# The low parts of the expert weights: two engines by pieces, or VectorE alone by units

### Which function is being tuned?

```python
def moe(h, router_w, router_b, w_gate, w_up, w_down):
    hf = h.reshape(bsz * seq, d)                       # 512 x 1024
    combine = grouped_router(hf, router_w, router_b)   # top 2 of 16 experts
    for e in range(N_EXPERTS):                         # 16
        act = jax.nn.silu(hf @ w_gate[e]) * (hf @ w_up[e])   # 1024 -> 512
        out = out + combine[:, e:e + 1] * (act @ w_down[e])  # 512 -> 1024
```

### Which lines change?

GpSimd makes no low parts in the expert stage: it copies the token numbers (`take`) and issues the gathers. VectorE makes the low parts, one operation for a unit, that is two pieces, and waits for both high parts first. TensorE waits for a unit where it waited for a piece. The mixer stage is as it was. In the order of VectorE, the first low part of the step at the entry stands behind `rows_of_places` and the others stay where the first of their two pieces stood. The helpers `on_pool`, `pool_count` and `dve_count` and their constants go; the diff below leaves out that, and the waits of the last expert, which are changed like the others.

```diff
@@ -481,12 +468,12 @@
                 nc.gpsimd.tensor_tensor(low_of_piece(p), raw_of(p), w_hi[:, p % SLOTS, :].bitcast(F32),
                                         ALU.subtract).then_inc(lo_pool, 1)
 
-            def gather(e, parity, count, before=None):
+            def take(e, parity):
 
                 nc.gpsimd.tensor_copy(tok_now[:, parity:parity + 1], tok_of[:, bass.ds(e, 1)]).then_inc(pool_step, 1)
-                pool.wait_ge(pool_step, count + 2)
-                if before:
-                    before()
+
+            def gather(parity):
+
                 pool.indirect_dma_start(x_rows[:, parity, :], None, h2_dram,
                                         bass.IndirectOffsetOnAxis(ap=tok_now[:, parity:parity + 1], axis=0))\
                     .then_inc(gathered[parity], 16)
...
@@ -518,34 +505,32 @@
             pool.wait_ge(s_h2st, 16 * T)
             pool.wait_ge(s_tok, 1)
             for e in range(2):
-                gather(e, e, e)
-            low(FIRST_MOE_PIECE + 2, FIRST_MOE_PIECE + 3)
-            low(FIRST_MOE_PIECE + 5, FIRST_MOE_PIECE + 6)
+                take(e, e)
+            for e in range(2):
+                pool.wait_ge(pool_step, e + 2)
+                gather(e)
+            pool.wait_ge(gathered[0], 16)
+            take(2, 0)
             pool.wait_ge(s_xrTh, 2)
-            gather(2, 0, 2)
-            for n in (2, 5):
-                low(moe_piece(0, n), moe_piece(0, n) + 1)
-
-            def pool_step_of(i, h, fetch=True):
-
-                def low_of(n):
-                    low(moe_piece(h, n), i * (2 * STEP_PIECES) + (moe_piece(h, n) + 1))
-                low_of(8)
-                low_of(11)
-                if fetch:
-                    pool.wait_ge(s_xrTh, i * 4 + (2 * h + 4))
-                    gather(i * 2 + (3 + h), (1 + h) % 2, i * 2 + (3 + h), lambda: low_of(14))
-                else:
-                    low_of(14)
-                if not (isinstance(i, int) and i == 7):
-                    low_of(17)
+            pool.wait_ge(pool_step, 4)
+            pool.wait_ge(gathered[1], 16)
+            take(3, 1)
+            gather(0)
+
+            def fetch_tokens(i, h):
+
+                pool.wait_ge(s_xrTh, i * 4 + (2 * h + 4))
+                pool.wait_ge(pool_step, i * 2 + (3 + h) + 2)
+                pool.wait_ge(gathered[h], i * 16 + 32)
+                take(i * 2 + (4 + h), h)
+                gather((1 + h) % 2)
 
             with pool.Fori(0, 6) as i:
-                pool_step_of(i, 0)
-                pool_step_of(i, 1)
-            pool_step_of(6, 0)
-            pool_step_of(6, 1, fetch=False)
-            pool_step_of(7, 0, fetch=False)
+                fetch_tokens(i, 0)
+                fetch_tokens(i, 1)
+            pool.wait_ge(s_xrTh, 28)
+            pool.wait_ge(pool_step, E + 1)
+            gather(1)
 
             pool.wait_ge(s_route, 1)
@@ -1024,17 +1009,15 @@
             link(v.scalar_tensor_tensor(out=rt(15), in0=bank[:, 2, 0:T * E], scalar=1.0, in1=mask16[:], op0=ALU.add, op1=ALU.mult))
             link(v.tensor_scalar(rankm[:], rt(15), -1.0, None, ALU.add))
 
+
             def low(p, ready):
-                dve.wait_ge(hi_ready, ready)
-                v.tensor_tensor(low_of_piece(p), raw_of(p), w_hi[:, p % SLOTS, :].bitcast(F32),
-                                ALU.subtract).then_inc(lo_dve, 1)
-
-            def low_static(ns):
-                for n in ns:
-                    if not on_pool(n):
-                        low(FIRST_MOE_PIECE + n, FIRST_MOE_PIECE + n + 1)
-
-            low_static(range(0, 8))
+                dve.wait_ge(hi_ready, ready + 1)
+                u = unit_of(p) % RING
+                v.tensor_tensor(ring_lo[u][:], ring[:, u, :], w_hi[:, p % SLOTS:p % SLOTS + 2, :].bitcast(F32)
+                                .rearrange("p a n -> p (a n)"), ALU.subtract).then_inc(lo_dve, 1)
+
+            for n in range(0, 8, 2):
+                low(FIRST_MOE_PIECE + n, FIRST_MOE_PIECE + n + 1)
 
             def turned_low(count):
                 for half in range(2):
@@ -1064,20 +1047,18 @@
             def dve_step_of(i, h, turn=True, keep=True, stored=True):
 
                 def low_of(n):
-                    m = n % STEP_PIECES
-                    if not on_pool(m):
-                        low(moe_piece(h, n), i * (2 * STEP_PIECES) + (moe_piece(h, n) + 1))
+                    low(moe_piece(h, n), i * (2 * STEP_PIECES) + (moe_piece(h, n) + 1))
                 if keep:
                     keep_outputs((1 + h) % 2, i * (2 * STEP_PIECES) + moe_piece(h, 0), (i * 16 + (16 * h - 16)) if stored else None)
-                for n in range(6, 10):
+                for n in (6, 8):
                     low_of(n)
                 act_low(i * 2 + (h + 1))
-                for n in range(10, 14):
+                for n in (10, 12):
                     low_of(n)
                 if turn:
                     turned_low(i * 4 + (2 * h + 5))
                 gated_act((1 + h) % 2, i * 2 + (h + 2), i * (2 * STEP_PIECES) + (moe_piece(h, 0) + 8))
-                for n in range(14, 18 if turn else 16):
+                for n in (14, 16) if turn else (14,):
                     low_of(n)
                 if not turn:
                     keep_outputs(0, moe_piece(15, 0), 16 * 7)
@@ -1146,16 +1127,15 @@
                 weights_of_choice(n)
             normalise()
             weights_of_experts()
+            rows_of_places()
             low(moe_piece(0, 0), moe_piece(0, 0) + 1)
-            rows_of_places()
-            low(moe_piece(0, 1), moe_piece(0, 1) + 1)
             for n in range(2):
                 rows_of_choice(n)
             overflows_of_any()
             overflows_of_experts()
             turned_low(3)
             gated_act(0, 1, FIRST_MOE_PIECE + 8)
-            for n in (3, 4):
+            for n in (2, 4):
                 low(moe_piece(0, n), moe_piece(0, n) + 1)
             last_picks()
             dve_step_of(0, 0, keep=False)
@@ -1463,15 +1443,10 @@
                     if q % 2 == 0:
                         pe.wait_ge(s_xTlo, tokens - 1 + q // 2)
                     p = moe_piece(h, n) if h >= 0 else FIRST_MOE_PIECE + n
-                    if h >= 0:
-                        if on_pool(n):
-                            pe.wait_ge(lo_pool, i * (2 * POOL_STEP) + (POOL_0 + POOL_STEP * h + pool_count(n + 1)))
-                        else:
-                            pe.wait_ge(lo_dve, i * (2 * DVE_STEP) + (DVE_0 + DVE_STEP * h + dve_count(n + 1)))
-                    elif on_pool(n):
-                        pe.wait_ge(lo_pool, FIRST_MOE_PIECE + pool_count(n + 1))
-                    else:
-                        pe.wait_ge(lo_dve, dve_count(n + 1))
+                    if n % 2 == 0 and h >= 0:
+                        pe.wait_ge(lo_dve, i * (2 * STEP_UNITS) + (4 + STEP_UNITS * h + n // 2 + 1))
+                    elif n % 2 == 0:
+                        pe.wait_ge(lo_dve, n // 2 + 1)
                     for kk in range(2):
                         k = 2 * q + kk
                         m = three(bank[:, first_bank, :], (xT_hi[:, k, :], xT_lo[:, k, :]),
```

More of the change, by code:

```diff
@@ L64, in trunk_kernel @@
     STEP_UNITS, STEP_PIECES = 6, 12
[L66 to L77, removed]
     BASE = -(-nc.sbuf_base // 32) * 32
@@ L1518, in waits @@
                 def waits(k):
[L1519 to L1523, removed]
+                    if k % 2 == 0:
+                        pe.wait_ge(lo_dve, i * (2 * STEP_UNITS) + (4 + STEP_UNITS * h + 4 + k // 2 + 1))
                 out_proj([moe_piece(h, 8 + k) for k in range(4)], waits)
@@ L1541, in last_waits @@
             def last_waits(k):
[L1542 to L1545, removed]
+                if k % 2 == 0:
+                    pe.wait_ge(lo_dve, 4 + STEP_UNITS * 15 + k // 2 + 1)
             out_proj([moe_piece(15, k) for k in range(4)], last_waits)
```

### What did one profiled run look like?

One profiled execution on the slowest core, in us unless ns is written; L12 is line 12 of the kernel. 1 busy time (PEld: TensorE's weight loads), 2 busy tenths in 40 slices (PEclk: granted clock), 3 DMA queues, 4 the chain that ended last, 5 costly groups with the idle time before them and its releaser, 6 DMA issues.

```text
span 594.6 us, 7312 instructions
## 1 busy us (share of the span) xinstructions
PE 537.2 (90%) x2530; PEld 407.2 (68%) x2531; DVE 435.6 (73%) x483; ACT 303.1 (51%) x376; POOL 320.5 (54%) x152
## 2 busy tenths in 40 slices
PE   1789999999987998869989999989999899999974
PEld 0268888875836875437767888778887788887741
DVE  1151204445587329698999999999999999999937
ACT  3165432220142016306766877768777687777502
POOL 0039503370065106272876778777787777886350
PEclk9999999999999999979999999999999999999998
DMA  8999532229899414137889999999999999992084
GB/s 329 415 385 406 217 123 90 74 73 402 305 361 394 167 72 142 72 99 288 285 321 335 395 394 401 401 388 391 395 401 402 382 393 394 401 407 118 36 280 181
DMA packets 64122, 171.11 MB, mean 288 GB/s; under 512 B 4362, under 2 KB 5458, under 8 KB 61028
## 3 DMA queue, kind: packets, MB, share of 16 engines
q1 hardware_dynamic: 56512, 151.04, 67.5%
q0 software_dynamic: 4032, 14.68, 6.5%
q10 hardware_dynamic: 3556, 5.09, 2.4%
HBM read 158.73 MB, written 12.08 MB: 287 GB/s over the span
## 4 chain that ended last, share of the span: by engine, by line
DVE 40%; PE 38%; issue 12%; DMA 5%; ACT 2%; SPq 1%; DVEq 0%; POOL 0%; POOLq 0%; ACTq 0%
DVE ring_lo L1029 24%; PE bank L1314 10%; PE bank L1316 10%; PE bank L1315 10%; DMA ring<-in_w_ada 3%; PE bank L1262 3%; DVE y_rows L1062 3%; DVE xT_lo L1042 2%; DVE h_tok L924 2%; PE bank L1309 1%; DMA y_back<-y_dram,row_of 1%; DVE fT_lo L1047 1%; DVE act L1053 1%; DVE hT_lo L898 1%; PE bank L1277 1%
## 5 line engine op out<-in xcount | busy, mean ns | idle before, releaser
L481 POOL TENSOR_TENSOR ring_lo<-ring,w_hi 128x1024 fp32r<-128x1024 f32 x91 | 252.8, 2791 | 181.1 <-ACT w_hi L591 180.8
L1029 DVE TENSOR_TENSOR ring_lo<-ring,w_hi 128x1024 fp32r<-128x1024 f32 x129 | 242.9, 1931 | 1.2 <-ACT w_hi L591 1.2
L591 ACT ACTIVATE w_hi<-ring 128x1024 fp32r<-128x1024 f32 x220 | 218.7, 1059 | 39.6 <-PE bank L1316 20.6
L1314 PE MATMUL bank<-w_hi,xT_hi 128*128 128x512 f32 x256 | 102.9, 402 | 13.9 <-DVE xT_lo L1042 8.9
L1316 PE MATMUL bank<-ring_lo,xT_hi 128*128 128x512 f32 x256 | 100.8, 394 | 0.0
L1315 PE MATMUL bank<-w_hi,xT_lo 128*128 128x512 f32 x256 | 100.5, 393 | 0.0
L1314 PEld LDWEIGHTS bank<-w_hi,xT_hi 128*128 128x128 f32 x256 | 48.6, 190 | 27.0 <-DVE xT_lo L1042 9.2
L1316 PEld LDWEIGHTS bank<-ring_lo,xT_hi 128*128 128x128 f32 x256 | 48.5, 189 | 10.5
L1315 PEld LDWEIGHTS bank<-w_hi,xT_lo 128*128 128x128 f32 x256 | 48.6, 190 | 9.5
L1314 PE MATMUL bank<-w_hi,hT_hi 128*128 128x512 f32 x128 | 50.1, 392 | 2.0 <-DVE ada L885 1.9
L1314 PE MATMUL bank<-w_hi,fT_hi 128*128 128x512 f32 x128 | 51.3, 401 | 0.0
(11 more groups left out here) (218 smaller groups left out, 662.5 us busy)
## 6 DMA issues: line engine op xcount, KB each, us to landing
ring<-in_exp_w_gate SPq DMA_DIRECT2D x32, 1024.0 KB, 7.5
ring<-in_exp_w_up SPq DMA_DIRECT2D x32, 1024.0 KB, 7.1
ring<-in_exp_w_down SPq DMA_DIRECT2D x32, 1024.0 KB, 7.5
ring<-in_w_ada SPq DMA_DIRECT2D x24, 1024.0 KB, 13.8
ring<-in_w_in SPq DMA_DIRECT2D x10, 1024.0 KB, 15.7
y_dram<-y_rows SPq DMA_DIRECT2D x15, 512.0 KB, 7.4
ring<-in_w_out SPq DMA_DIRECT2D x4, 1024.0 KB, 14.3
xs<-in_x ACTq DMA_DIRECT2D x4, 512.0 KB, 7.0
```

The source lines that it names most:

```text
L481: nc.gpsimd.tensor_tensor(low_of_piece(p), raw_of(p), w_hi[:, p % SLOTS, :].bitcast(F32), ALU.subtract).then_inc(lo_pool, 1)
L591: nc.scalar.activation(w_hi[:, p % SLOTS, :], raw_of(p), ACT.Copy).then_inc(hi_ready, 1)
L1029: v.tensor_tensor(low_of_piece(p), raw_of(p), w_hi[:, p % SLOTS, :].bitcast(F32), ALU.subtract).then_inc(lo_dve, 1)
L1314: mm(out_ap, a_hi, b_hi, start=first, stop=False)
```

### How long did it take before?

| | before |
|---|---|
| time, median of 3 runs | 599.44 us |
| the profiled execution | 596.35 us, span 594.6 us |
| busy in the span | TensorE 90%, VectorE 73%, GpSimd 54%, ScalarE 51% |
| chain that ended last | VectorE 40%, TensorE 38%, issue 12%, DMA 5% |
| TensorE busy in 290 to 330, 330 to 370, 370 to 410, 410 to 450 us | 36.37, 40.00, 36.94, 39.49 us of 40 |
| VectorE busy in the same | 40.00 us each |
| GpSimd busy in the same | 29.82, 33.00, 28.34, 33.90 us |
| one low part of 1024 columns on VectorE with GpSimd at rest (at 365.30 us) | 1.21 us |
| one operation of 512 columns on VectorE (`fT_lo` at 366.44 us) | 0.68 us |

### Did it help?

Run time went down by 3.4%.

The kernel after takes 579.34 us, the median of 4 runs (578.97 to 582.77), against 600.57 us for the kernel before in 4 runs. The ratio is 0.9655, with a 95% interval of 0.9591 to 0.9718: it is faster by 3.4%, more than twice the 9 us that were forecast, and outside the range.

What follows compares the result with a forecast made beforehand. TensorE was taken to limit mid-stage, with VectorE just behind it and setting the pace at both ends. Gains of 2 (entry) + 2.5 (first two steps) + 2 (mid-stage) + 2.5 (end) = 9 us gave 590.5 us, range 585.5 to 597.

Steps and rivals of the forecast that it cites:

- TensorE sets the pace of mid-stage: Mid-stage of the experts: TensorE's own work of 17.97 us per expert stays the limit, so little is won there.
- hiccups: Mid-stage of the experts: the little still to be won where TensorE stays the limit, perhaps 2 us.
- the two engines slow each other: Mid-stage: VectorE's low parts take 1954 ns each, against 1.21 us for one with GpSimd at rest.
- at the entry four units take 9.1 us in place of 11.20 for six low parts: Entry of the expert stage: TensorE waits 5.11 us for the token low part behind these; 2 us go.
- 2.5 us go while VectorE catches up in the first two steps: First two expert steps: TensorE is idle 3.6 us of 40; about 2.5 us of that should go.
- 2.5 us go at the end, ahead of the last stored outputs: End of the expert stage: two low parts take 4.48 us, undisturbed 2.4; with the backlog gone, 2.5 us are gained.
- The strongest way to the other side: Expert steps: VectorE's long units delay small parts; 0.6 us lost in each of 15 steps eats the gain, 600 us.

### Why was the prediction half the gain, and outside its range?

The forecast was a gain of 9 us, to 590.5 us, and 585.5 us at the least. The kernel after took 579.34 us against 600.57, and 17.3 us lie between the two profiled spans. Below, the turn of an activation is the transpose that TensorE makes once for each of the 16 experts; the time from one to the next is a step.

**The main cause of the measured outcome.** Two subtractions with their inputs in SBUF, one on VectorE and one on GpSimd, exclude each other for the whole of an operation, so the third of the low parts that GpSimd took made VectorE slower than if it had done all of them alone. With 8 pieces and GpSimd's 4 between them, VectorE needed 18.7 us per expert (8 x (1.954 - 0.07) + 6 x 0.60, the 0.07 being the overlap of neighbours); with all 12 and GpSimd at rest, 16.9 us by units (6 x 2.21 + 3.6) or 17.3 by pieces (12 x 1.14 + 3.6). TensorE needs 17.73. The limit went from VectorE to TensorE, and a step from 18.74 to 17.73 us on average: 14.1 of the 17.3 us between the profiled spans. TensorE never waited for a low part of GpSimd in the kernel before; all its waits of mid-stage were for VectorE. With VectorE making all low parts by pieces of 1024 columns, the kernel took 578.51 us, no other than with units (579.34), and a step 17.77; so it was leaving GpSimd out, and not the longer operations. With extra GpSimd subtractions whose results nobody used, steps went from 17.73 to 20.70 us; with memsets in their place (8.3 us per step) they stayed at 17.69.

The Trainium skill, on the page "SBUF — State Buffer", section "Who interferes with whom", has it that a VectorE instruction with two SBUF inputs contends with a GpSimd instruction that reads SBUF, not with one that only writes it. By its section "SBUF: two separate sides", whichever of the two starts first has the shared pair of ports for its whole instruction, and the other is blocked. By that rule the run with memsets should lose nothing, and in that with subtractions each engine should wait out the other's operation. Both came out so: with subtractions VectorE's units took 2.76 us on average in place of 2.29, and one that began 1.83 us ahead of the end of a GpSimd operation ended 2.15 us behind it. VectorE's operations with one input in PSUM keep 0.68 us throughout (`xT_lo` of the kernel before: 673 to 692 ns over 32, at 354.12 us with GpSimd subtracting beside it).

**That TensorE sets the pace of mid-stage, because neighbouring experts' outputs are kept 17.97 us apart and this is TensorE's own work for one expert: this is the step that failed.** The 17.97 us were VectorE's cycle, in a stretch in which it was falling behind. TensorE's own step is 17.70 to 17.73 us, as the turns of the activation show in both kernels. VectorE lost about 0.25 us on TensorE in each such step, and when the slack was used up TensorE stood. From the timeline of the kernel before, at such a place:

```profile
375.09 0.49 PE L1314 MATMUL bank<-w_hi,xT_hi 128*128 128x512 f32 x1 [0.49 <-DVE xT_lo L1042]
...
382.14 0.50 PE L1314 MATMUL bank<-w_hi,xT_hi 128*128 128x512 f32 x1 [0.89 <-DVE ring_lo L1029]
...
389.55 1.09 PE L1453 MATMUL bank<-ident,x_rows 128*128 128x128 f32 x8 [1.67 <-DVE fT_lo L1047]
```

Three waits, all for VectorE, each at another line, 3.05 us in all; the turns of the activation around them lie 18.46 and 20.76 us apart. VectorE's own cycles there, again by the outputs kept:

```profile
358.61 1.27 DVE L1062 TENSOR_TENSOR y_rows<-bank,g_b 128x512 f32<-128x512 f32 x2
...
382.01 1.27 DVE L1062 TENSOR_TENSOR y_rows<-bank,g_b 128x512 f32<-128x512 f32 x2
...
397.32 1.27 DVE L1062 TENSOR_TENSOR y_rows<-bank,g_b 128x512 f32<-128x512 f32 x2
```

These are 23.40 and 15.31 us, 2.8 us more than two of 17.97. So most of TensorE's 3.05 us is not the 0.25 us of each step but a place where GpSimd's pieces fall worse for VectorE: three low parts from 367.04 us take 7.32 us where three from 349.10 took 5.10. Why they fall so there was not tried. Called hiccups and priced at 2 us for the whole middle, these came back every 75 us or so. From the third turn of an activation to the fifteenth, 12 steps, the kernel before took 221.0 us and the kernel after 212.8: 8.2 us and not 2. The count was at hand: VectorE was never idle from 290 to 550 us, so its mean cycle was the stage's mean step, 18.7 us.

**That the two engines slow each other was right, and its size was in the row, but it was not carried through.** The mean of 1954 ns against 1.21 us undisturbed was 0.74 us on each of 8 pieces, 6 us per expert, and so 18.7 us for VectorE's work. The forecast used the undisturbed length for the time after, yet judged the time before by one pair of rows.

**That at the entry four units take 9.1 us in place of 11.20 for six low parts, 2 us: right at its place, partly given back.** They took 8.90 us and TensorE began 2.29 us earlier, but at the first turn of an activation only 1.2 us were left. Of the 1.1 us given back, 0.5 is a wait of TensorE for the first long unit of the next expert; the rest was not traced.

**That 2.5 us go while VectorE catches up in the first two steps: too small, for the same reason as the middle.** From the first turn of an activation to the third it was 41.4 us before and 35.5 after: 5.9 us. Some waits of TensorE were expected to stay, but in the kernel after it had none there.

**That 2.5 us go at the end, ahead of the last stored outputs: nearly right.** From the fifteenth turn of an activation to the last stored outputs 13.3 us became 11.6 (561.12 and 544.07 us), 1.7 us; to the end of the span 46.8 us became 44.9, 1.9 us. The chain runs from these outputs through their store and the gather of `y_back`, and not through the outputs kept later.

**The strongest way to the other side, that a unit waits for two high parts and delays the small parts behind it, 0.6 us in each of 15 steps, did not happen** in the kernel after. VectorE had 10.4 us of idle time between 320 and 540 us, and TensorE did not wait for it there. Something like it was seen where GpSimd had its share back beside the long units: there VectorE stood 3.58 us for a high part, a unit waited for two GpSimd pieces and took 6.40 us, TensorE stood 2.68 us for it, and the kernel took 632.65 us.

### What carries over to other kernels?

Before splitting elementwise work between VectorE and GpSimd, add up VectorE's operations that read two inputs from SBUF and GpSimd's that read SBUF: if they exclude each other, that sum, and not the larger half, is about what a step takes. Here it is 8 x 1.14 + 4 x 2.35 = 18.5 us, against 18.74 measured on average, where all on VectorE needed 17.3. It is no exact bound: without the ends of the operations, which do overlap, it is 8 x 1.08 + 4 x 2.27 = 17.7 us, and single cycles took 17.97; and a bad order can cost far more, 22.2 us a step where the sum was 18.2. Compare an operation's median or smallest length with its mean; a mean of 1931 ns over a median of 1221 is waiting that the profile counts as work. For the pace of a stage take the mean over many steps, and time it on the engine that is said to be the limit: the rhythm of another engine can be its own.

### What was not expected of the hardware?

- GpSimd was held as much as VectorE: its copy of one token number per partition takes 0.18 us alone, and 1.18 us (median before) up to 2.41 us (after, at 291.43 us) when VectorE is at a low part. With VectorE making all low parts by pieces, such a copy took 3.12 us from 291.89 us, to the end of a row of four pieces (290.36 to 294.98 us): that one piece ended and the next began did not let it in.
- A GpSimd subtraction of 1024 columns took at least 2.34 us in the kernel before, with two different inputs and an fp32r output, but as little as 1.90 us with one constant tensor read as both inputs into a float32 output. Which of the differences makes it was not tried.
- Weights landed later after the change, 11.1 to 12.0 us after their issue (medians) in place of 7.1 to 7.5, at 399 to 401 GB/s from 330 to 450 us in place of 393 to 397, and nobody waited for them in mid-stage. There may be little left there: the fastest slice in any of these profiles shows 419 GB/s.
